# Loading three of eight weight blocks as 128 columns at once in the up projection of a decoder trunk

### Which function is being tuned?

```python
h = modulate(rms_norm(x, g_mix[l]), shift_m, scale_m)
q, k, v, u, vs, gate_a, gate_s = jnp.split(h @ w_in[l], splits, axis=-1)
...
merged = jax.nn.sigmoid(gate_a) * y_attn + jax.nn.sigmoid(gate_s) * y_sgu
x = x + gate_m[:, None, :] * (merged @ w_out[l])

h = modulate(rms_norm(x, g_ffn[l]), shift_f, scale_f)
act, lin = jnp.split(causal_dwconv(h @ w_up[l], w_conv[l], b_conv[l]), 2, axis=-1)
x = x + gate_f[:, None, :] * ((jax.nn.silu(act) * lin) @ w_down[l])
return rms_norm(x, g_final)
```

### Which lines change?

Blocks 2, 4 and 6 of each of the 44 up tiles become one matmul with a stationary operand of 128 columns, which writes all 128 partitions; the other five stay two matmuls with 64 columns each. The other callers of `dense` are as before.

```diff
-            def dense(to, t, first, blocks, moving):
+            def dense(to, t, first, blocks, moving, whole=()):
 
                 for b in range(blocks):
                     at = slice((first + b) * P, (first + b + 1) * P)
-                    ins = halves(to, tile_at(t)[:, at], moving(b), b == 0, b == blocks - 1)
+                    if b in whole:
+                        ins = pe.matmul(to, tile_at(t)[:, at], moving(b), start=b == 0, stop=b == blocks - 1)
+                    else:
+                        ins = halves(to, tile_at(t)[:, at], moving(b), b == 0, b == blocks - 1)
                 return ins
...
                     wait_landed(pe, ("tile", t))
-                    dense(turned(UP_BANKS[g % 4])[:, j], t, 0, BLOCKS, h2_part if t == T_UP else of(h2)).then_inc(tile_done, 1)
+                    dense(turned(UP_BANKS[g % 4])[:, j], t, 0, BLOCKS, h2_part if t == T_UP else of(h2),
+                          whole=(2, 4, 6)).then_inc(tile_done, 1)
```

### Where does the old version spend its time?

How to read it: one execution, slowest core, us unless ns; L and a number is a source line. 1 busy time by engine, 2 the same in 40 slices (tenths; PEclk the granted TensorE clock), 3 DMA queues, 4 the chain that set the end, 5 groups by cost and what they waited for, 6 DMA issues and landing times.

```text
span 302.3 us, 7123 instructions; the slowest of 8 cores (295.6 to 302.3 us)
## 1 busy us (share of the span) xinstructions
PE 237.6 (79%) x3156; PEld 159.4 (53%) x3156; DVE 126.6 (42%) x326; ACT 60.0 (20%) x140; POOL 11.6 (4%) x26
## 2 busy tenths in 40 slices
PE   4329999999625799789887867587977676979992
PEld 1104444444225322668776867587977576963331
DVE  1898767778723645544330212322042222222003
ACT  2712121101100200332331201213123111124001
POOL 0200000000000000000009200000000000000000
PEclk9999999999965599997998979678886867677886
DMA  6999999999999999999999999999999999999101
GB/s 163 299 333 319 342 334 317 343 328 339 299 340 323 332 340 335 334 320 313 322 330 348 320 318 317 326 343 327 340 312 314 339 308 344 340 321 298 48 0 35
DMA packets 26125, 90.71 MB, mean 300 GB/s; under 512 B 3052, under 2 KB 3564, under 8 KB 26095
## 3 DMA queue, kind: packets, MB, share of 16 engines
q1 hardware_dynamic: 26095, 90.26, 91.0%
HBM read 89.99 MB, written 0.26 MB: 299 GB/s over the span
## 4 chain that ended last, share of the span: by engine, by line
PE 45%; DMA 30%; SPq 12%; issue 9%; DVE 3%; ACT 0%; DVEq 0%
PE bank L580 30%; DMA ring<-w_modT 23%; SPq L226 11%; PE bank L765 8%; DMA ring<-tiles 6%; DVE ring L387 1%; PE bank L746 1%; PE bank L660 1%; PE bank L645 1%; PE bank L598 1%; PE bank L672 1%; PE bank L730 1%; SPq L218 1%; PE bank L671 1%; PE bank L744 1%
## 5 line engine op out<-in xcount | busy, mean ns | idle before, releaser
L580 PE MATMUL bank<-h,ring 128*64 128x66 f32 x2176 | 89.4, 253 | 33.4 <-issue 15.5
L580 PEld LDWEIGHTS bank<-h,ring 128*64 128x64 f32 x2176 | 84.6, 166 | 40.5 <-issue 32.7
L387 DVE CUSTOM_DVE_ANT_0 ring<-ring,c_act 128x1024 f32<-128x1024 f32 x48 | 58.5, 1224 | 37.2 <-DMA ring<-w_modT 36.7
L541 DVE SCALAR_TENSOR_TENSOR conv<-bank,cols,conv 128x64 f32<-128x64 f32 x88 | 18.9, 278 | 60.2 <-ACT conv L343 59.8
L618 PE MATMUL bank<-h,ring 128*128 128x512 f32 x64 | 31.4, 636 | 5.9 <-ACT h L287 5.9
L622 PE MATMUL bank<-ring,h 128*128 128x512 f32 x64 | 28.8, 592 | 0.0
L343 ACT ACTIVATE conv<-bank,cols 128x64 f32<-128x64 f32 x44 | 14.2, 403 | 60.5 <-PE bank L580 60.5
L618 PEld LDWEIGHTS bank<-h,ring 128*128 128x128 f32 x64 | 13.0, 205 | 23.9 <-issue 23.9
L765 PE MATMUL bank<-ring,glu 128*64 128x512 f32 x88 | 24.0, 718 | 0.0
L622 PEld LDWEIGHTS bank<-ring,h 128*128 128x128 f32 x64 | 12.2, 190 | 15.3 <-issue 15.3
L765 PEld LDWEIGHTS bank<-ring,glu 128*64 128x64 f32 x88 | 7.4, 164 | 15.6 <-issue 15.6
(11 more groups left out here) (108 smaller groups left out, 172.4 us busy)
## 6 DMA issues: line engine op xcount, KB each, us to landing
ring<-tiles SPq DMA_DIRECT2D x118, 512.0 KB, 19.3
ring<-w_modT SPq DMA_DIRECT2D x48, 512.0 KB, 19.1
h<-xT SPq DMA_DIRECT2D x4, 512.0 KB, 7.0
spatial<-w_near SPq DMA_DIRECT2D x1, 264.0 KB, 16.7
out<-v SPq DMA_DIRECT2D x2, 128.0 KB, 1.8
spatial<-w_far SPq DMA_DIRECT2D x1, 132.0 KB, 13.8
bias<-b_tok SPq DMA_DIRECT2D x1, 132.0 KB, 15.1
mask<-causal_mask SPq DMA_DIRECT2D x1, 132.0 KB
```

Source lines behind the costliest of these rows:

```text
L387: dve.tensor_tensor_reduce(w, w, c_act[:], 1.0, 0.0, ALU.mult, ALU.add, mod_sum[:, MODS[i]:MODS[i] + 1]) \
L541: ins = dve.scalar_tensor_tensor(out=conv[:, g % 3, j], in0=turned(UP_BANKS[g % 4])[:, j, tap:tap + OWN], scalar=cols[:, at:at + 1], in1=c ...
L580: ins = pe.matmul(to[at], w[:, at], moving, start=first, stop=last)
```

### How fast was the old version?

| | us |
|---|---|
| median of 2 runs | 307.23 (305.93 to 308.52) |
| the profiled execution, its own time | 304.08 |
| its span on the slowest core (core 2) | 302.3 |
| TensorE busy on that core | 237.6 (79%) |
| VectorE busy | 126.6 (42%) |
| ScalarE busy | 60.0 (20%) |
| DMA | 90.71 MB, mean 300 GB/s |

### Did it help?

Change in run time: +10.3%.

| | us |
|---|---|
| kernel before, 10 runs | 307.03 (304.76 to 311.89) |
| changed kernel, six of 13 runs (see below) | 335.2 to 339.1 |
| ratio, changed kernel to kernel before | 1.1025, 95% interval 1.0957 to 1.1092 |
| span of core 2 in the profiled execution | 329.5 (302.3 before) |

The change makes the kernel 10% slower.

What follows compares the result with a forecast made beforehand. It took TensorE and what feeds it, not weight transfers, as the bound. On core 2, 66 us of tiles plus 3 us of gaps make 69 us against 72.2 us, about 3 us less: 303.5 us expected, range 298 to 310.

Steps and rivals of the forecast that it cites:

- the price of the added work: Up stage: 132 whole blocks at 262 ns in place of pairs of halves at 144 ns, 15.6 us more work.
- the forecast clock: Up stage, core 2: with short gaps the granted clock averages 0.81, after gaps above 2 us 0.63; 44 tiles take about 66 us.
- The down stage is unchanged: Down matmuls behind the up stage, 23.85 us on core 2, were to stay as they were.
- the unexplained gaps: Up stage, core 2: "issue" gaps of 1 to 2.2 us, roughly 15.4 us together; most can go, 3 us assumed left.
- the delivery of instructions: Up stage: instructions inferred to arrive at about 7 us per four tiles; at 13 calls a delivery lasts 4.9 tiles.
- The counter-case: Up stage: clock stays mixed, work grows by 20 us, gaps shrink only by 13 to 15 us; ending near 312 us.

### Why was the prediction wrong?

The forecast was 303.5 us, 298 to 310; the changed kernel took 335.2 to 339.1 us, 10% longer than the one before (ratio 1.1025, interval 1.0957 to 1.1092).

**The main cause: changing the width of the weight load costs time at every change.** With blocks 2, 4 and 6 of eight whole, each tile changes six times between 64-column and 128-column loads. With the same three whole blocks put side by side (5, 6, 7; two changes a tile) a tile fell from 2.13 to 1.55 us at full clock and the up stage on a core from 112.1 to 84.4 us, at the same number and shape of calls. That is 27.7 us of the 34.0 us by which the stage had grown (78.05 to 112.1 us on core 2, 77.2 to 112.1 us on core 5). A change costs (2.13 - 1.55) / 4 = 0.15 us at full clock; the prices of uniform streams leave 0.13 to 0.14 us. Letting the whole blocks write to another PSUM bank left every piece of the tile as it was, so it is no wait for sums in a shared PSUM region. The weight load stands idle for 0.07 us at each change, in the changed kernel as with the blocks side by side, and never where all blocks are whole. The Trainium skill, page TensorEngine Tiling, section Key Properties, states that changing the tiling mode, and not just the tile, drains TensorE. The traces agree that each change costs time, some 0.15 us with this matmul shape, and show the idle weight load beside it; a drain as such they do not show.

**The step that failed** was the price of the added work. The prediction took the new work as the number of whole blocks times what one costs more than a pair of halves. It took 262 ns for a whole block from eight whole matmuls in a row (the sum of squares, 2.10 us) and 144 ns for a pair of halves from 64 calls of halves in a row, and charged the difference, 132 x 118 ns = 15.6 us. Both rows were of streams of one width. Neither had a change in it, and the kernel with the change has 44 x 6 = 264 of them. Measured, these changes come to some 40 us (36 tiles x 6 x 0.14 and 8 tiles x 6 x 0.20 us), which the prediction had put at nothing. The prices within one width were fair, although its two rows were at different clocks (0.91 and 0.81): with all eight blocks whole a block took 0.223 us at full clock, 0.10 us more than a pair of halves, 13 us for 132 blocks. Mixed, it came to 0.37 us, and the lone pair of halves beside it to 0.27 in place of 0.124. The tile that alternates was even slower (2.13 us) than the tile made of whole blocks alone (1.79 us).

**The clock went both ways, and hardly moved the sum.** The prediction held that short gaps would keep the granted clock at 0.81 on core 2. Here the gaps vanished, and the first eight tiles ran at 0.50, the 1.2 GHz level, with PE shown busy 10.00 of 10.00 us: 220.88 - 192.13 = 28.75 us. The other 36 ran at 1.00, 2.13 us each. A mixed tile at 0.81 took 2.43 us on another core, so 44 at the forecast clock would have taken 44 x 2.43 = 107 us (an estimate), and they took 28.75 + 36 x 2.13 = 105.4 us. Against full clock throughout, the half-clock start costs 28.75 - 8 x 2.13 = 12 us: with `spread` moved ahead of the first tile those tiles ran at 1.00 and the changed kernel took 321.2 and 324.4 us, some 14 us less, since `spread` then also fills a wait. The two causes overlap: a change of width costs more at half clock ((3.56 - 2.77) / 4 = 0.20 us), so their amounts aren't to be added up. What holds the clock down isn't the alternation: with all eight blocks whole, and with the whole blocks side by side, the first eight tiles ran at 0.50 too, while the kernel before, behind the same wait, was back at 0.81 within its first eight tiles. Why halves bring it back and whole blocks don't stays open. The Trainium skill, page TensorE: Matmul & The Clock Gate, Part 1, says that hardware sets the clock by how busy the engine has been lately. The trace agrees that idling precedes the fall (a wait of 3.2 us from 188.9 to 192.1), but PE is shown busy without a break at either level.

**"The down stage is unchanged" held at an equal clock.** On core 5 it took 18.91 us before and after. On core 2 it fell from 23.85 us at a granted clock of 0.79 to 18.91 us at 1.00. With the stage 34.0 us longer on that core and its start 1.6 us earlier, that gives 34.0 - 4.9 - 1.6 = 27.5 us, against 329.5 - 302.3 = 27.2 us between the two spans.

**The gaps did go, as forecast; that whole blocks can pay rests on one run.** The prediction said that the unexplained gaps, 15.4 us of the stage, would mostly go with fewer calls. In the changed kernel no gap was left, but there the tiles are so slow that this alone proves little. With adjacent whole blocks and `spread` first, tiles took 1.55 us without gaps, less than the kernel before with its gaps ((268.70 - 220.84) / 28 = 1.71 us a tile on core 5), and the kernel took 299.4 us in one run, against 308.8 to 309.1 us in three runs of the kernel before and 305.0 us in its fastest. With all blocks as halves and `spread` first the gaps stayed (about 7.0 and 6.5 us for every four tiles) and the time was 302.6 to 307.0 us, not clearly different from before. With the whole blocks side by side and `spread` in its old place there was no gain (310.8 against 305.2 us, one run of each). That the gaps are the delivery of instructions stays an inference: their pace of 256 matmul and load records, and 23 packets in the instruction queue in place of 25, fit it, and no run changed the delivery alone. At that pace, 1.71 us for 16 calls, 13 calls would take 1.39 us (an estimate), less than the 1.55 us that the tile needs anyway, so the lack of gaps there is no surprise.

**The counter-case was aimed at the wrong thing.** It allowed for 312 us from a mixed clock. It had no term for the cost between neighbours, and so neither it nor the upper bound of 310 us came near.

### What carries over to other kernels?

Price a matmul by a row in which its neighbours are those that it will have: a sequence that alternates the width of weight loads has a cost for each change (0.13 to 0.15 us here, more than the 0.10 us by which a whole block exceeds a pair of halves) that no row of a uniform stream shows. Count the changes first; the same three whole blocks cost six changes a tile or two, and 28 us of stage time lay between. And ask what the clock will be when a stage starts behind a wait, since PE was shown busy without a break at 1.2 GHz as at 2.4 (12 us of the stage here).

### What was not expected of the hardware?

- A change between 64-column and 128-column loads costs some 0.15 us at the 2.4 GHz level and 0.20 us at 1.2 GHz, with 66 moving columns in fp32, also between different PSUM banks; the weight load is idle for 0.07 us of it.
- A stream that alternates widths ran for 28.75 us at a granted clock of 0.50 with PE busy without a break, one of whole blocks alone for 27.54 us, and the mixed stream ran for over 70 us at 1.00 once the matmuls of `spread` had gone before.
- Gaps of 1 to 3 us after every 64 calls of halves, which even out stretches at different clocks to 6.4 to 7.3 us for four tiles, vanish at 1.55 us a tile of 13 calls and stay at 16 calls.
